# Whole weights for the first two groups behind each norm of a fused four-layer block stack

## The chip, the core and the metric

The kernel runs on one core of a Trainium2 chip. The metric is the device time of one execution in microseconds (us); the median of three runs is compared.

## The reference, cut to what matters

Two layers of one kind (FIRST: a three-branch mixer and a gated convolution feed-forward) are followed by two of another (SECOND: three attention-like branches and a squared-ReLU feed-forward). The width is 1024, the sequence 256, and all is in fp32. Each layer has two norms, and behind each stands a projection:

```python
def rms_norm(x, g):
    y = x * lax.rsqrt(jnp.mean(x * x, axis=-1, keepdims=True) + NORM_EPS)
    return y * g

for layer in range(2):                       # FIRST
    u = rms_norm(h, norm_mix_g[layer]);  p = u @ w_in[layer]
    ...                                      # three branches, gates
    h = h + merged @ w_o[layer]
    u = rms_norm(h, norm_ffn_g[layer]);  h = h + conv_glu(u, w_up[layer], ...)
h = rms_norm(h, norm_final_g)
for layer in range(2):                       # SECOND
    ... x @ w_in ... x = x + mix @ w_out
    h2 = rms_norm_2(x, g_mlp_norm)
    x = x + jnp.square(jax.nn.relu(h2 @ w_up)) @ w_down
```

The scale rsqrt(mean) is one number per token, so it can be applied to `h*g` before a projection or to the projection's result.

## The kernel before, in words

Activations lie transposed: `h` and `u` are 128 partitions x 8 k-tiles x 256 tokens. All weights come as one stream of 128x128 fp32 blocks. Four blocks are a piece (256 KB). SyncE loads pieces in order into `ring`, 8 pieces deep; a slot is refilled when TensorE has counted `pieces_used` past it. Before TensorE may use a piece, ScalarE rounds it into `hi_ring` (4 pieces deep, `hi.make`, line 1435), and GpSimd (line 1317) or VectorE (line 1999) writes the remainder over the piece itself (`ring_split`). `BY_VECTOR1` and `BY_VECTOR2` say which engine writes which remainder. A block then costs three matmuls of the reduced type fp32r (`mm3`): hi x hi, hi x lo and lo x hi. The activation is split likewise into `u_hi` (ScalarE, `norm_hi`) and `u_lo` (VectorE, `norm_parts`).

Each engine has one program written out by hand, in fixed order; semaphores join them. A projection is cut into groups of at most two 128-row output tiles, and each group accumulates in one of 8 PSUM banks that are used in turn (`groups1`, `groups2`).

There are eight norms: at the head, in the middle of each of the four layers (`norm2`), and between layers (`norm`). A norm goes so. The projection in front of it ends with five groups (`LAST_WO` or `LAST_D`). For each, VectorE adds the bank into `h` (`add_last`, line 1935), ScalarE squares the fresh part (`last_squares`), and VectorE adds the squares of the second and third group to those of the first (line 1939). TensorE then multiplies four tiles of squares by a matrix of ones in plain fp32 (`norm_total`): the sum over the features, in every partition. ScalarE takes Ln, Exp and a square (`guess_norm`), VectorE refines (`refine_norm`, lines 1897, 1890 and 1891) and writes `u` and `u_lo` part by part (lines 1961 and 1966). TensorE fills the time with eight or sixteen matmuls on ones (`keep_warm`) and then runs the first two groups behind the norm together (`project_first`): 32 blocks, k-tile by k-tile, so that it can start on the first part of `u`. At the end of the FIRST layers a second sum, over `h` times the final norm's gain (`gained`), is made as well, since two norms follow each other there.

The groups of the first pair are `A0` and `A1` (FIRST, mixer), `cq0` and `ckv` (SECOND, mixer), `U0` and `U1` (feed-forward). In the FIRST layers ScalarE reads them first, with a scale and bias for each row; in the SECOND feed-forward ScalarE applies Relu and VectorE squares.

## Time and profile before

| | us |
|---|---|
| median of 3 runs | 2051.21 |
| the runs | 2045.13, 2051.21, 2057.02 |
| profiled execution, its time | 2048.42 |
| its span, first to last instruction | 2046.5 |
| around the span | 1.92 |

TensorE is the busiest engine; its mean granted clock over the span is 0.959 of the full one. The share of busy time is an average over many stages, so the stretches around the eight norms are read by themselves.

### The profile page before, as it was taken

The page shows a single profiled execution, that of the slowest core. Times are in us where ns is not written, and L with a number is a line of the kernel's source. Part 1 is how long each engine was busy: PE and PEld are TensorE (multiplying, and loading weights), DVE is VectorE, ACT ScalarE, POOL GpSimd, SP SyncE. Part 2 cuts the span into 40 slices and gives each one's busy share as a digit, 9 for nine tenths or more (in the row PEclk, how much of TensorE's full clock was granted, in tenths as well). Part 3 has the DMA queues.
Part 4 walks back from the last instruction along what each step waited for, and adds up shares of the span by engine and source line. Part 5 has one row for each costly group of instructions (what it writes and reads, how often), then busy time and mean ns, then how long its engine had stood idle before and what let it go on. Part 6 is the DMA issues. An engine that isn't in the chain of part 4 may idle for free.

```text
span 2046.5 us, 44566 instructions
## 1 busy us (share of the span) xinstructions
PE 1883.6 (92%) x16390; PEld 1778.9 (87%) x16390; DVE 1293.0 (63%) x1943; ACT 1140.5 (56%) x1924; POOL 1037.9 (51%) x742
## 2 busy tenths in 40 slices
PE   8889889999999889888999999988899998879999
PEld 8778779999999778778999989866899997669999
DVE  3487725669913397824669963476786536777764
ACT  5653455456755654445557755665555457465544
POOL 5663449839986573448929985741200045411000
PEclk9999989999999999979999999997999999779999
DMA  6432015656665432005656664420366653205665
GB/s 208 122 103 71 23 39 158 176 145 186 188 187 164 124 114 74 23 22 154 176 151 179 187 173 133 150 89 21 112 183 202 193 166 113 72 17 154 186 193 173
DMA packets 146922, 271.20 MB, mean 133 GB/s; under 512 B 16433, under 2 KB 16946, under 8 KB 146738
## 3 DMA queue, kind: packets, MB, share of 16 engines
q1 hardware_dynamic: 145296, 264.97, 45.2%
q10 hardware_dynamic: 1442, 3.66, 0.5%
q8 instruction: 130, 2.13, 0.4%
q14 instruction: 54, 0.44, 0.1%
HBM read 267.52 MB, written 1.05 MB: 131 GB/s over the span
## 4 chain that ended last, share of the span: by engine, by line
PE 65%; DVE 15%; ACT 9%; POOL 8%; issue 3%; DMA 0%; ACTq 0%; DVEq 0%; SPq 0%
PE bank L649 63%; POOL ring_split L1317 8%; ACT arena L1351 7%; ACT hi_ring L1351 1%; PE bank L758 1%; DVE arena L1891 1%; DVE u L1961 1%; DVE arena L1890 1%; DVE arena L2062 1%; DVE arena L1975 1%; DVE arena L1974 0%; DVE arena L2109 0%; DVE arena L1973 0%; ACT L1351 0%; DVE arena L2464 0%
## 5 line engine op out<-in xcount | busy, mean ns | idle before, releaser
L1317 POOL TENSOR_TENSOR ring_split<-ring,hi_ring 128x512 fp32r<-128x512 f32 x682 | 969.1, 1449 | 736.7 <-ACT hi_ring L1351 730.9
L1351 ACT ACTIVATE hi_ring<-ring 128x512 fp32r<-128x512 f32 x1002 | 619.3, 630 | 555.1 <-PE bank L649 532.0
L649 PE MATMUL bank<-u_hi,hi_ring 128*128 128x256 f32 (+1 forms) x2480 | 676.1, 285 | 47.3 <-POOL ring_split L1317 39.7
L649 PE MATMUL bank<-u_split,hi_ring 128*128 128x256 f32 (+1 forms) x2480 | 665.4, 281 | 1.6 <-DVE u_split L1966 1.4
L649 PE MATMUL bank<-u_hi,ring_split 128*128 128x256 f32 (+1 forms) x2480 | 665.0, 281 | 0.0
L649 PEld LDWEIGHTS bank<-u_hi,hi_ring 128*128 128x128 f32 (+1 forms) x2480 | 452.3, 188 | 61.8 <-POOL ring_split L1317 41.1
L649 PEld LDWEIGHTS bank<-u_split,hi_ring 128*128 128x128 f32 (+1 forms) x2480 | 452.4, 188 | 4.0 <-DVE u_split L1966 2.4
L649 PEld LDWEIGHTS bank<-u_hi,ring_split 128*128 128x128 f32 (+1 forms) x2480 | 452.2, 188 | 0.9
L1999 DVE TENSOR_TENSOR ring_split<-ring,hi_ring 128x512 fp32r<-128x512 f32 x320 | 215.3, 694 | 111.9 <-ACT hi_ring L1351 108.1
L649 PE MATMUL bank<-arena 64*64 64x64 f32 (+6 forms) x3680 | 240.3, 255 | 14.6 <-DVE arena L2109 9.3
L649 PEld LDWEIGHTS bank<-arena 64*64 64x64 f32 (+3 forms) x3680 | 210.4, 155 | 49.5 <-issue 29.7
L649 PE MATMUL bank<-hidden_hi,hi_ring 128*128 128x256 f32 x864 | 241.9, 280 | 10.1 <-POOL ring_split L1317 10.1
L649 PE MATMUL bank<-hidden_lo,hi_ring 128*128 128x256 f32 x864 | 240.8, 279 | 0.0
L649 PE MATMUL bank<-hidden_hi,ring_split 128*128 128x256 f32 x864 | 240.8, 279 | 0.0
L1351 ACT ACTIVATE arena<-bank 128x512 f32<-128x512 f32 (+5 forms) x262 | 131.4, 502 | 144.6 <-PE bank L649 105.7
L1351 ACT ACTIVATE arena<-arena 128x1024 f32<-128x1024 f32 (+8 forms) x205 | 156.3, 762 | 38.8 <-DVE arena L2509 16.4
L649 PEld LDWEIGHTS bank<-hidden_hi,hi_ring 128*128 128x128 f32 x864 | 163.6, 189 | 11.8 <-issue 6.4
L649 PEld LDWEIGHTS bank<-hidden_lo,hi_ring 128*128 128x128 f32 x864 | 164.4, 190 | 0.0
L649 PEld LDWEIGHTS bank<-hidden_hi,ring_split 128*128 128x128 f32 x864 | 163.7, 189 | 0.0
L649 PE MATMUL bank<-arena,cst 128*128 128x256 f32 (+2 forms) x378 | 105.4, 424 | 13.6 <-ACT arena L1351 12.9
L1351 ACT ACTIVATE arena<-bank,par 128x256 f32<-128x256 f32 x140 | 75.1, 536 | 43.4 <-PE bank L649 40.2
L649 PEld LDWEIGHTS bank<-arena,cst 128*128 128x128 f32 (+2 forms) x378 | 72.1, 203 | 29.9 <-ACT arena L1351 16.6
(246 smaller groups left out, 2407.0 us busy)
## 6 DMA issues: line engine op xcount, KB each, us to landing
ring<-in_stream SPq DMA_DIRECT2D x1002, 256.0 KB, 2.8
par<-in_params ACTq DMA_DIRECT2D x3, 637.0 KB, 4.3
h<-in_x SPq DMA_DIRECT2D x4, 256.0 KB, 4.3
cst<-in_cst SPq DMA_DIRECT2D x1, 993.0 KB
out<-h ACTq DMA_DIRECT2D x3, 256.0 KB, 2.8
par<-in_params ACTq DMA_DIRECT2D x1, 633.0 KB, 8.3
out<-h ACTq DMA_DIRECT2D x2, 128.0 KB, 2.3
msk<-in_masks SPq DMA_DIRECT2D x1, 104.0 KB
```

The costliest lines, as they stand in the source:

```text
L649: ins = nc.tensor.matmul(o, l, r, start=start, stop=stop)
L758: ins = nc.tensor.transpose(bank[:, i * P:(i + 1) * P], a, ident)
L1317: G.tensor_tensor(ring_lo[:, c, :], ring[:, c, :], hi_ring[:, q % HI_RING, :].bitcast(F32), ALU.subtract).then_inc(lo_by_pool, 1)
L1351: return nc.scalar.activation(o, i, f, **kw)
L1890: C.link(V.scalar_tensor_tensor(sq, sq, -0.5, y, ALU.mult, ALU.mult))
L1891: C.link(V.scalar_tensor_tensor(buf, sq, 1.5, buf, ALU.add, ALU.mult))
L1961: ins = V.scalar_tensor_tensor(u[:, k, :], h[:, k, :], gain[:, k:k + 1], buf, ALU.mult, ALU.mult)
L1975: C.link(V.tensor_tensor(x_, x_, t, ALU.add))
L1999: V.tensor_tensor(ring_lo[:, c, :], ring[:, c, :], hi_ring[:, q % HI_RING, :].bitcast(F32), ALU.subtract).then_inc(lo_by_vector, 1)
L2062: C.link(V.scalar_tensor_tensor(v3(bonus, 4)[:, j, :], pa[:, j, :], p("r_k")[:, j:j + 1], v3(kmod, 4)[:, j, :], ALU.mult, ALU.mult))
```

## The change

The 32 blocks of each first pair (8 pieces, one filling of the ring) are no longer split. TensorE multiplies them whole, in plain fp32, straight from `ring`, as soon as they have landed (`project_whole`, `Weights.whole`). The activations of this pair are `h` times the norm's gain, without the norm's scale; VectorE writes them (`gained_part`) right behind each of the five adds into `h`. The sums for the norm are taken inside the pair, behind its first k-tile; VectorE now adds all five groups' squares, so that the sum takes two matmuls and not four. The matmuls on ones go; at the head 28 of them (128 columns each) stand where 12 and 16 stood. The scale is applied to the pair's result: VectorE multiplies the two banks in place (`rescale`, FIRST layers), into the tile that ScalarE wrote before (`cq0`, `ckv`), or together with the ReLU (`U0`, `U1`, SECOND layers). The third group is the first that reads the normed `u`. Pieces are numbered anew for the split ring, and ScalarE makes one split piece more behind each of the first two groups (`hi.more`).

```diff
-BY_VECTOR1 = {"A second", "WO", "U second"}
-BY_VECTOR2 = {"cq second", "WO", "U second", "D"} | {f"U{i}" for i in range(2, 16)}
+WHOLE1 = {"A first", "A second", "U first", "U second"}
+WHOLE2 = {"cq first", "cq second", "U first", "U second"}
+BY_VECTOR1 = {"WO"}
+BY_VECTOR2 = {"WO", "D"} | {f"U{i}" for i in range(2, 16)}
...
+    def whole(self, q):
+        p, at = q // PIECE, q % PIECE * P
+        if p >= self.seen:
+            self.pe.wait_ge(self.landed[p % RING], (p // RING + 1) * 16)
+            self.seen = p + 1
+        return self.ring[:, p % RING, at:at + P]
...
-                def project_first(names, first, warm, with_ones=0):
+                def project_whole(names, act, parts, beside, with_ones=0):
                     open_ = [B.open(pe, name) for name in names]
-                    keep_warm(open_[0], warm)
                     for _ in range(with_ones):
                         mm(open_[0][:, 0:P], ones, ones)
...
                     for k in range(KD):
+                        if k in starts:
+                            pe.wait_ge(S["gained_parts"], parts + starts.index(k) + 1)
+                        for t in range(4):
+                            end = k == KD - 1 and t % 2 == 1
+                            mm(open_[t // 2][:, t % 2 * T:(t % 2 + 1) * T], W.whole(q + 4 * k + t), act[:, k, :], k == 0 and t % 2 == 0, end, ...)
                         W.done(q + 4 * k + 3)
+                        beside(k)
...
-                def norm_total(name, act, which):
+                def norm_total(name, act, signal, n):
                     bank = B.open(pe, name)
-                    pe.wait_ge(S["sums_ready"], past["sums_ready"] + which + 1)
+                    pe.wait_ge(S[signal], n)
                     for i in range(2):
-                        mm(bank[:, 0:T], ones, act[:, i, :], i == 0, False)
-                    for i in (KD - 2, KD - 1):
-                        pe.wait_ge(S["squares_ready"], ...)
-                        mm(bank[:, 0:T], ones, act[:, i, :], False, i == KD - 1, ...)
+                        mm(bank[:, 0:T], ones, act[:, i, :], i == 0, i == 1, full=name if i else None)
...
-                norm_total("norm2", squares, 0)
-                project_first(("U0", "U1"), 5, 8)
+                def total2(k):
+                    if k == 0:
+                        norm_total("norm2", squares, "sums_ready", past["sums_ready"] + 1)
+                project_whole(("U0", "U1"), mid_whole1, past["gained_parts"], total2)
                 for i in range(2, 22):
-                    project(f"U{i}", 2, u_parts)
+                    project(f"U{i}", 2, u_parts, ready=normed(5) if i == 2 else None)
...
+            def gained_part(C, dst, gain, part_):
+                for k in range(part_.start, part_.stop):
+                    ins = V.tensor_scalar(dst[:, k, :], h[:, k, :], gain[:, k:k + 1], None, ALU.mult)
+                C.link(ins, S["gained_parts"])
...
# add_last, for each of the five parts j
                     C.link(V.tensor_tensor(o, o, bank[:, ...], ALU.add), S["h_ready"])
-                    if sums and j in (1, 2):
+                    if whole is not None and j:
                         dve.wait_ge(S["squares_ready"], past["squares_ready"] + 5 * which + j + 1)
-                        C.link(V.tensor_tensor(dst[:, 0:2, :], dst[:, 0:2, :], dst[:, 2 * j:2 * j + 2, :], ALU.add), ...)
+                        C.link(V.tensor_tensor(dst[:, into, :], dst[:, into, :], dst[:, part_, :], ALU.add), S["sums_ready"] if j == 4 else None)
+                    if whole is not None:
+                        gained_part(C, whole, gain, part_)
...
+            def rescale(C, B, names, factor):
+                for name in names:
+                    bank = B.wait(dve, name)
+                    C.link(V.tensor_tensor(v3(bank[:, :], 2), v3(bank[:, :], 2), spread(factor, 2), ALU.mult), S["raw_scaled"])
...
# SECOND feed-forward, groups U0 and U1
+                        C.link(V.scalar_tensor_tensor(v3(x_, 2), v3(bank[:, :], 2), 0.0, spread(dn, 2), ALU.max, ALU.mult))
...
# ScalarE, behind the groups 0 and 1 of the FIRST feed-forward
+                        if i < 2:
+                            hi.more()
```

## Rows read from the trace of the kernel before

**Rows 1.** The page's parts 1 and 4: engines, and the chain by engine.
```profile
PE 1883.6 (92%) x16390; PEld 1778.9 (87%) x16390; DVE 1293.0 (63%) x1943; ACT 1140.5 (56%) x1924; POOL 1037.9 (51%) x742
...
PE 65%; DVE 15%; ACT 9%; POOL 8%; issue 3%; DMA 0%; ACTq 0%; DVEq 0%; SPq 0%
```

**Rows 2.** The chain around the first layer's second norm: start, length, what.
```profile
424.89 8.92 PE bank L649 x69
...
433.90 0.48 ACT arena L1351
...
438.17 11.35 PE bank L649 x94
```

**Rows 3.** Windows, each from a projection's end to its first pair's end: length, engines' busy time.
```profile
2.78:29.20 26.42, 23.88 (x160) 23.09 (x160) 14.55 (x25) 13.28 (x23) 8.28 (x7) 0.94 0.70 244
431.91:449.58 17.67, 16.75 (x123) 15.74 (x121) 11.50 (x21) 9.45 (x18) 5.82 (x6) 1.00 0.41 120
630.16:648.12 17.96, 16.76 (x123) 15.76 (x122) 11.79 (x24) 9.44 (x18) 5.49 (x5) 1.00 0.42 118
1052.37:1069.95 17.58, 17.21 (x122) 15.87 (x121) 11.63 (x21) 9.43 (x18) 6.04 (x6) 1.00 0.45 121
1258.36:1280.98 22.62, 22.46 (x147) 20.56 (x146) 16.44 (x34) 11.28 (x22) 5.74 (x5) 1.00 0.31 95
1465.74:1484.42 18.68, 17.13 (x120) 15.71 (x121) 13.79 (x26) 10.38 (x20) 2.65 (x2) 1.00 0.36 113
1651.65:1669.33 17.68, 16.75 (x122) 15.75 (x121) 11.49 (x21) 9.44 (x18) 5.29 (x5) 1.00 0.45 120
```

**Rows 4.** TensorE's timeline in 431.91 to 449.58: start, length, what, records, idle before.
```profile
431.91 1.89 PE L649 MATMUL bank<-arena,cst 128*128 128x256 f32 x8
433.63 3.62 PE L649 MATMUL bank<-cst 128*128 128x256 f32 x16
438.17 0.74 PE L649 MATMUL bank<-u_hi,hi_ring 128*128 128x256 f32 x4 [0.92 <-ACT u_hi L1351]
```

**Rows 5.** Its weight loads under the matmuls on ones.
```profile
433.42 3.43 PEld L649 LDWEIGHTS bank<-cst 128*128 128x128 f32 x16
```

**Rows 6.** Groups of instructions by shape: busy us, mean ns, idle before.
```profile
L1935 DVE TENSOR_TENSOR h<-h,bank 128x256 f32<-128x256 f32 x16 | 6.7, 420 | 36.5 <-PE bank L649 36.1
...
L2038 DVE TENSOR_SCALAR arena<-arena,par 128x256 f32<-128x256 f32 x8 | 2.8, 353 | 0.5
...
L2049 DVE TENSOR_SCALAR arena<-arena,par 128x256 f32<-128x256 f32 x8 | 10.0, 1246 | 0.3
...
L1351 ACT ACTIVATE arena<-h 128x256 f32<-128x256 f32 x14 | 5.8, 415 | 13.9 <-DVE h L1935 13.9
```

**Rows 7.** VectorE's timeline at the end of the third layer's output projection.
```profile
1462.95 0.69 DVE L1935 TENSOR_TENSOR h<-h,bank 128x512 f32<-128x512 f32 x1
1464.34 1.60 DVE L1939 TENSOR_TENSOR arena<-arena 128x512 f32<-128x512 f32 x1 [0.70 <-ACT arena L1351]
1465.98 0.99 DVE L1935 TENSOR_TENSOR h<-h,bank 128x256 f32<-128x256 f32 x2
```

**Rows 8.** VectorE's timeline behind the norm between the two kinds of layers.
```profile
1276.49 0.68 DVE L1966 TENSOR_TENSOR u_split<-u,u_hi 128x512 fp32r<-128x512 f32 x1
```

**Rows 9.** TensorE's timeline at the head.
```profile
2.78 5.21 PE L770 MATMUL bank<-cst 128*128 128x128 f32 x24 [2.78 <-DMA cst<-in_cst]
...
10.39 3.73 PE L649 MATMUL bank<-cst 128*128 128x128 f32 x32
```

**Rows 10.** TensorE's timeline where it waits: in the first and the third layer.
```profile
65.38 0.42 PE L649 MATMUL bank<-u_hi,hi_ring 128*128 128x256 f32 x1 [3.40 <-POOL ring_split L1317]
...
455.86 0.38 PE L649 MATMUL bank<-u_hi,hi_ring 128*128 128x256 f32 x1 [1.88 <-POOL ring_split L1317]
...
1489.59 0.39 PE L649 MATMUL bank<-u_hi,hi_ring 128*128 128x256 f32 x1 [0.77 <-DVE ring_split L1999]
```

**Rows 11.** The window behind the longer of these waits; the clock stands third from the end.
```profile
65.40:69.60 4.20, 4.20 (x22) 3.79 (x24) 0.00 (x0) 0.63 (x1) 3.63 (x3) 0.59 0.21 62
```

More of the change, by code:

```diff
@@ L389, in groups2 @@
     g += ["bn", "ln", "mn0", "mn1"]
-    g += [*LAST_WO, "norm2"] + [f"U{i}" for i in range(16)] + [*LAST_D, "norm"]
+    g += [*LAST_WO, "U0", "U1", "norm2"] + [f"U{i}" for i in range(2, 16)] + [*LAST_D]
     return g
@@ L759, in turn @@
                     ins.then_inc(B.full_of(name), 1)
[L761 removed]
+                return mm, mm3, cut, after, keep_warm, project, project_whole, normed, project_rows, sums, total, norm_total, turn
             pe.wait_ge(ones_in, 16)
[L766 to L778 removed]
             for l in range(layers[0]):
```

253 lines of the change are left out of this document (134 added, 119 removed).

## The prediction

> **What bounds the kernel now.** I read the page first: TensorE is busy for 92% of the span, and the chain of work that ended last is TensorE for 65% of it [rows 1]. TensorE is thus the engine to relieve, but its busy time also holds the matmuls on ones, which do no work. So I then read the chain around one norm. It leaves TensorE at 433.81, when the sum over the squares is complete, passes through ScalarE and VectorE, and comes back at 438.17 with the first pair [rows 2]. For that long nothing useful can run on TensorE. The windows show what a norm costs in all: from the end of the projection in front of it to the end of the first pair behind it pass 17.67, 17.96, 17.58 and 17.68 us at four of the eight norms, 18.68 at the middle norms of both SECOND layers (one row stands for the two), 22.62 between the two kinds of layers and 26.42 at the head [rows 3]. The reader is to see that the pair itself takes only 11.41 of them (438.17 to 449.58, 96 matmuls of 0.119 each).
>
> **The matmuls.** A whole block is a plain fp32 matmul of 256 columns. The trace has this operation, with the same shape: the norm's four sums stand as eight records between 431.91 and 433.63, 0.43 us each, and eight matmuls on ones as sixteen records in 3.62 [rows 4]. Sixteen weight loads lie under those, 3.43 in all [rows 5], so loading doesn't add to 0.43 there. A pair of 32 whole blocks takes 32 x 0.4305 = 13.78, that is 2.37 more than now. In a middle norm the time between projection and pair is 6.26 now (431.91 to 438.17: four sums, eight matmuls on ones, a wait of 0.92 [rows 4]). Afterwards two sums are left of it, 0.86. A norm takes 13.78 + 0.86 = 14.64.
>
> The true price of one fp32 matmul can be had in another way. The Trainium skill, FP8 and Floating Point Precision, section TensorE Precision Notes, says that true fp32 goes through the array in four passes and the reduced form reads fp32 truncated. By this rule a whole block would be four of the 0.119 us passes, 0.476, against the 0.43 of the row, and the pair 15.2; the sum below would be 11.6 us smaller. The measurement of the same operation decides, and I take 0.43.
>
> **The four plain norms.** 17.67 - 14.64 = 3.03, and likewise 3.32, 2.94 and 3.04: together 12.3 us. This holds if nothing makes TensorE wait in the pair. What must be in time there: the pieces (8 of them fill the ring and have been loaded during the projection before), the parts of `h` times gain, and the sums. A part is one or two tensor-by-column multiplications of 128x256; the trace has them at 0.353 in one place and at 1.246 in another [rows 6]. Only the last part comes late, and TensorE needs it 12 us later. For the sums the last group takes add 0.42, square 0.415 and add 0.42 with 0.15 of gaps, 1.4 from the end of the projection [rows 6]; TensorE asks after the first k-tile, at 1.72. The norm's chain starts 0.9 later than now, and its last `u` part is ready some 14 us after the projection's end; the third group, the first to read `u`, starts at 14.64 and wants the last part 2.5 later. The new multiplication of the two banks by VectorE, 0.7 each, delays only readers that TensorE doesn't wait for soon. These edits cost nothing under that cover; without it each is paid in full, at most 1.4 per norm.
>
> **The two middle norms of the SECOND layers.** Here the five groups end close together. VectorE adds the third at 1462.95, waits 0.70 for its squares, adds them, and then does the last two groups' adds in one go [rows 7]. Afterwards each group is a chain of its own: add, wait for the square, add the square, write the part. From 1462.95 that is 1.39 + 0.7 + 0.7 for the third, 1.76 for the fourth and 1.4 for the fifth, and VectorE comes 0.7 late to it because of the earlier parts: the sums are ready at 1469.6. TensorE ends the projection at 1465.74 and asks at 1467.46; it waits 2.1. So 18.68 - 14.64 - 2.1 = 1.9, for two layers 3.9. The wait is the least certain term. Below it is zero; above it, with every part at 1.246 and the add at the 1.60 that the row shows, it is 7.5, and these two norms then lose 3.5 each. I take the lower durations: GpSimd, whose work lay beside the 1.60, has no pieces to split here any more.
>
> **Between the kinds of layers.** Pair and four sums are 15.5 in place of 22.62, but `u` isn't ready by then: its last part is done at 1277.17 [rows 8]. That moves by +0.9 (later sums), +0.45 (the product of two scales) and -1.3 (two remainders less between the parts): 1277.2. Two k-tiles of `cq1` follow, to 1277.9, where this group now ends 2.8 after 1280.98, at 1283.8. The gain is 5.9; with the slow VectorE durations 3, and 7.1 if TensorE alone decided.
>
> **The head.** The twelve opening matmuls take 5.0 (24 records in 5.21), the sixteen later ones 3.73 [rows 9]. Put in one row they are 8.7, and with 14.64 they come to 23.4 in place of 26.42: 3.0.
>
> **Behind the pair.** TensorE waits for split weights in the first group after the pair: 1.88 in both FIRST feed-forwards, 0.77 in both SECOND ones [rows 10], 5.3 in all. ScalarE gets to the fourth split piece only after the pair's results now. In the change this piece is made in front of the pair's end, since the whole pieces use none of the four places, and the next two are made between the first two results. I expect most of it to go, and take 4.
>
> **Sum.** 12.3 + 3.9 + 5.9 + 3.0 + 4 = 29.1 us. The profiled execution took 2048.42 (span 2046.5), so 2019.3 by that; the median of the runs shown is 2.8 higher. I predict 2021 as the median.
>
> **The rivals.** (a) *Part of it.* VectorE's added work falls into the serial parts: the waits behind the pair stay (-4), the wait in the SECOND middle norms takes its upper bound (-10.8), between the kinds only 3 is gained (-2.9). 11.4 us are left: 2039 against the median. For it speaks the 1.60 there [rows 7]; against it that GpSimd rests there. (b) *No gain.* What follows the pair is bound elsewhere, and takes back what came early: 2046 to 2051. Against it: in the chain TensorE goes on without a break for 11.35 us behind the start of the pair [rows 2], and no transfer or GpSimd wait is due at a fixed time. (c) *Slower.* Loading the whole weights is not hidden, because each block's weights are new while the ones are always the same. Then a block costs its two loads too, 0.43 + 0.43; 256 blocks would cost 110 us more, and the time would be 2129. It decides from 0.58 us per block on (the 29.1, and 10 more, over 256). [rows 5] speak against it: the ones are loaded again for every matmul, beneath the one before. (d) *Four passes of 0.119.* A whole block costs as much as four matmuls of the split pair, 0.476; 0.0455 more on 256 blocks leave 29.1 - 11.6 = 17.5 us, 2033. [rows 4] speak against it. It is what the skill's rule above would make.
>
> The clock is a fifth way. After a wait of 3.40 the granted clock was 0.59 over the next 4.2 us [rows 10, 11]: partly at the lower of its two levels, 1.2 GHz, where a matmul takes twice as long. The Trainium skill, TensorE: Matmul & The Clock Gate, section on the HAM clock gate, says likewise that the clock is throttled by default and that activity releases it; the change takes away matmuls that keep the engine active. By my sum the longest wait that the change leaves is 2.1, at two norms, so the sum stays. Were it the 7.5 of the bound, a few us of half clock would come on top at these two; this belongs to (a).
>
> **How the numbers follow.** Chances: the forecast (2011 to 2028) 0.64, (a) 0.18, (d) 0.03, (b) 0.08, (c) 0.07. A difference of 0.5%, about 10 us, is what a measurement of this kernel can tell from no change. Faster 0.85, same 0.08, slower 0.07. The forecast's own range comes from the bounds: everything at its best (5.3 behind the pair, no wait in the SECOND norms, 7.1 between the kinds) gives 36 us, 2012 to 2015; the runs shown lie 6 us to either side of their median. For 8 in 10 I add most of (a): 2010 to 2037.
>
> **What the profile after would show.** Windows from projection to pair's end of 14.6 at the four plain norms, 16.7 in the SECOND middle norms with one wait for VectorE behind the first four whole blocks, and a pair of 13.8 with no idle time in it. No wait above 0.5 in the group behind a pair. `cq1` starting 15.5 after the projection and waiting near its end for `u`. GpSimd with 32 pieces fewer, ScalarE with 64 fewer. The prediction is wrong if a whole block takes more than 0.45, if TensorE waits in the pair for a part or for the sums at the plain norms, or if waits of the size of the gain appear later in the same layer.

## The result and the profile after

The changed kernel takes 2040.73 us in the median against 2050.55 us for the kernel before: a ratio of 0.9946, 95% interval 0.9927 to 0.9966, so 7 to 15 us less where 29 were forecast. The profiled execution took 2041.09 us, its span is 2039.3. One execution of all those below, one of e3, was a slow one (2870.55 us at a granted clock of 0.575), and the ratio of e3 leaves it out.

The page of the changed kernel, its parts 1, 4 and 5 (the whole matmuls and their weight loads):

```profile
PE 1874.0 (92%) x15970; PEld 1760.3 (86%) x15970; DVE 1344.1 (66%) x2010; ACT 1095.0 (54%) x1852; POOL 985.5 (48%) x710
...
PE 51%; DVE 28%; POOL 8%; ACT 8%; issue 3%; DMA 0%; DVEq 0%; ACTq 0%; SPq 0%
...
L664 PE MATMUL bank<-arena,ring 128*128 128x256 f32 x512 | 113.3, 379 | 0.0
L664 PEld LDWEIGHTS bank<-arena,ring 128*128 128x128 f32 x512 | 96.7, 190 | 12.8
```

The reader is to see two things. The 256 whole blocks stand as 512 records without any idle time in front of them by this view, and their loads lie under them. And VectorE's share of the chain that ended last has gone from 15% to 28% [rows 1], which suggests that something behind the pairs now runs at VectorE's pace.

The windows of the changed kernel, each from a projection's end (at the head: from the first matmul on ones) to its pair's end, columns as in [rows 3]:

```profile
2.77:26.45 23.68, 23.68 (x124) 21.95 (x125) 12.69 (x23) 8.33 (x15) 3.95 (x4) 1.00 0.78 272
432.73:447.37 14.64, 14.64 (x71) 12.67 (x69) 11.32 (x18) 6.97 (x13) 4.82 (x4) 1.00 0.46 144
628.83:643.41 14.58, 14.58 (x71) 12.67 (x69) 11.31 (x18) 6.86 (x13) 4.89 (x4) 1.00 0.49 146
1051.27:1065.91 14.64, 14.64 (x71) 12.67 (x69) 11.32 (x18) 6.97 (x13) 5.16 (x4) 1.00 0.48 145
1259.07:1274.52 15.45, 15.45 (x75) 13.44 (x73) 12.25 (x24) 6.92 (x14) 3.23 (x3) 1.00 0.48 138
1466.70:1483.67 16.97, 14.72 (x71) 12.67 (x69) 13.07 (x29) 6.94 (x14) 0.00 (x0) 1.00 0.42 125
1650.31:1664.82 14.51, 14.51 (x70) 12.67 (x69) 11.24 (x18) 6.86 (x13) 4.98 (x4) 1.00 0.50 147
1849.43:1866.40 16.97, 14.73 (x70) 12.67 (x69) 13.16 (x29) 7.06 (x14) 0.00 (x0) 1.00 0.41 124
```

These are the windows that the prediction gave: 14.6 (forecast 14.64), 15.45 (15.5), 16.97 (16.7) and 23.68 (23.4). Against [rows 3] they are 2.74, 3.03, 3.38, 2.94, 7.17, 1.71, 3.17 and 1.71 us shorter, together 25.9. So nearly all of the gain arrives at the pair's end, and the time was lost again behind it. GpSimd's column shows one cause to come: 3 to 5 us of work in six of the eight windows, which the prediction did not count. In the middle norms of the SECOND layers, where the prediction had it at rest, it did rest (0.00).

Where it went is read from the stretches between the windows, from a pair's end to the next projection's end. Each kernel has two profiled executions (the second are e9 and e10 below); the times are the differences of the starts of TensorE's first matmuls behind each boundary, in e10 to about 0.1:

| stretch | before | before, second | after | after, second | means' difference |
|---|---|---|---|---|---|
| mixer 1 | 402.7 | 402.5 | 406.3 | 403.1 | +2.1 |
| feed-forward 1 | 180.6 | 180.6 | 181.5 | 183.4 | +1.8 |
| mixer 2 | 404.3 | 405.3 | 407.9 | 405.2 | +1.8 |
| feed-forward 2 (last FIRST layer) | 188.4 | 189.9 | 193.2 | 193.4 | +4.1 |
| mixer 3 | 184.8 | 188.1 | 192.2 | 192.1 | +5.7 |
| feed-forward 3 | 167.2 | 167.8 | 166.6 | 170.0 | +0.8 |
| mixer 4 | 188.4 | 188.1 | 184.6 | 184.3 | -3.8 |
| feed-forward 4 | 167.2 | 167.2 | 170.0 | 170.0 | +2.7 |

The sum is +15.2, and 25.9 - 15.2 = 10.7 us lies between the differences of the medians, 9.8 here and 11.2 with e9. A stretch alone repeats only to some 3 us (see below); the waits in it repeat to a few tenths. The head of the kernel before does not repeat that well either: in e10 the pair was read 1.1 us earlier (28.16 in place of 29.28), while [rows 3] show the first execution's head at a granted clock of 0.94. So about 1 us of the head's 2.74 is chance. TensorE's timeline of the changed kernel, the waits that stand for the losses (start, length, what, records, idle before and who ended it):

```profile
29.36 0.38 PE L664 MATMUL bank<-u_hi,hi_ring 128*128 128x256 f32 x1 [1.15 <-DVE u_split L1996]
457.48 0.39 PE L664 MATMUL bank<-u_hi,hi_ring 128*128 128x256 f32 x1 [0.74 <-POOL ring_split L1322]
459.74 0.39 PE L664 MATMUL bank<-u_hi,hi_ring 128*128 128x256 f32 x1 [0.57 <-POOL ring_split L1322]
571.35 0.36 PE L664 MATMUL bank<-hidden_hi,hi_ring 128*128 128x256 f32 x1 [3.92 <-POOL ring_split L1322]
1231.77 0.58 PE L664 MATMUL bank<-hidden_hi,hi_ring 128*128 128x256 f32 x1 [5.19 <-POOL ring_split L1322]
1277.53 0.38 PE L664 MATMUL bank<-u_hi,hi_ring 128*128 128x256 f32 x1 [1.95 <-DVE u_split L1996]
1280.97 0.58 PE L664 MATMUL bank<-u_hi,hi_ring 128*128 128x256 f32 x1 [2.49 <-DVE u_split L1996]
1470.83 1.10 PE L664 MATMUL bank<-arena,cst 128*128 128x256 f32 x4 [2.25 <-DVE arena L1967]
```

The same waits of the kernel before, where it had them, in its down projections:

```profile
572.13 0.36 PE L649 MATMUL bank<-hidden_hi,hi_ring 128*128 128x256 f32 x1 [2.86 <-POOL ring_split L1317]
1232.15 0.38 PE L649 MATMUL bank<-hidden_hi,hi_ring 128*128 128x256 f32 x1 [2.86 <-POOL ring_split L1317]
```

The last line of the first fence is the wait for the sums that the prediction had at 2.1. The two at 457.48 and 459.74 are what is left of 1.88 [rows 10]. The others are new or longer.

Two of these places cost more than their idle time, since TensorE's granted clock fell there. These are windows behind the wait of 3.92 and around the second wait of `cq1` in the changed kernel (length, TensorE's busy time and records, granted clock), then the same places in the kernel before:

```profile
571.40:575.40 4.00, 4.00 (x21) 0.57 0.27 79
1278.60:1285.40 6.80, 4.43 (x21) 0.51 0.16 43
```
```profile
572.20:576.20 4.00, 4.00 (x34) 1.00 0.39 128
1281.00:1287.80 6.80, 6.80 (x60) 1.00 0.60 191
```

In 4 us 21 matmuls were started where 34 were before: the clock was near its lower level of 1.2 GHz behind an idle time of 3.92, and at the full level behind one of 2.86. By the 13 missing matmuls of 0.118 that is an estimated 1.5 us in feed-forward 1, and by the 4.43 us for 21 matmuls some 1.9 between the kinds. e9 shows the same two drops (0.57 and 0.51). The length of one wait does not settle it: in feed-forward 2 of the kernel before the clock was 0.75 over the 6.8 us behind a wait of 2.86. VectorE and GpSimd beside a norm (the second layer's first) show how the late `u` comes about:

```profile
638.11 2.68 POOL L1322 TENSOR_TENSOR ring_split<-ring,hi_ring 128x512 fp32r<-128x512 f32 x2 [2.04 <-ACT hi_ring L1356]
```
```profile
637.75 0.42 DVE L1996 TENSOR_TENSOR u_split<-u,u_hi 128x256 fp32r<-128x256 f32 x1
638.21 2.85 DVE L1991 SCALAR_TENSOR_TENSOR u<-h,par,rn 128x256 f32<-128x256 f32 x2
...
645.63 1.43 DVE L2004 TENSOR_TENSOR bank<-bank,rn 128x512 f32<-128x512 f32 x2
```

Two instructions that take 0.88 us together elsewhere take 2.85 while GpSimd makes two remainders. The last part of `u` is ready at 645.1, 16.3 us behind the projection's end (the prediction said some 14), and only then comes the rescaling of the two banks, which ScalarE waits for.

### The profile page after: what moved, and what is told of

It reads as the page before. It is cut to its first block, busy times and chain, and to the rows that moved or that the text cites. A ratio compares the mean times of both kernels' runs of the same rounds, so it can differ in the third digit from the quotient of the medians.

```text
span 2039.3 us, 43660 instructions
## 1 busy us (share of the span) xinstructions
PE 1874.0 (92%) x15970; PEld 1760.3 (86%) x15970; DVE 1344.1 (66%) x2010; ACT 1095.0 (54%) x1852; POOL 985.5 (48%) x710
## 3 DMA queue, kind: packets, MB, share of 16 engines
q10 hardware_dynamic: 1442, 3.66, 0.5%
q8 instruction: 127, 2.08, 0.4%
## 4 chain that ended last, share of the span: by engine, by line
PE 51%; DVE 28%; POOL 8%; ACT 8%; issue 3%; DMA 0%; DVEq 0%; ACTq 0%; SPq 0%
PE bank L664 50%; POOL ring_split L1322 8%; ACT arena L1356 6%; DVE arena L2428 4%; DVE hidden_lo L1901 3%; DVE hidden_hi L1900 2%; DVE arena L2434 2%; DVE u_split L1996 1%; ACT hi_ring L1356 1%; PE bank L772 1%; DVE u L1991 1%; DVE arena L1908 1%; DVE arena L1907 1%; DVE arena L2103 1%; DVE arena L2011 1%
## 5 line engine op out<-in xcount | busy, mean ns | idle before, releaser
L1322 POOL TENSOR_TENSOR ring_split<-ring,hi_ring 128x512 fp32r<-128x512 f32 x650 | 917.4, 1439 | 756.1 <-ACT hi_ring L1356 752.9
L1356 ACT ACTIVATE hi_ring<-ring 128x512 fp32r<-128x512 f32 x938 | 580.1, 630 | 553.7 <-PE bank L664 516.8
L664 PE MATMUL bank<-u_hi,hi_ring 128*128 128x256 f32 (+1 forms) x2224 | 635.5, 286 | 47.4 <-POOL ring_split L1322 41.5
L664 PE MATMUL bank<-u_split,hi_ring 128*128 128x256 f32 (+1 forms) x2224 | 622.8, 280 | 0.0
L664 PE MATMUL bank<-u_hi,ring_split 128*128 128x256 f32 (+1 forms) x2224 | 622.3, 280 | 0.0
L664 PEld LDWEIGHTS bank<-u_hi,hi_ring 128*128 128x128 f32 (+1 forms) x2224 | 416.2, 187 | 61.8 <-POOL ring_split L1322 43.3
L664 PEld LDWEIGHTS bank<-u_split,hi_ring 128*128 128x128 f32 (+1 forms) x2224 | 416.2, 187 | 1.7
L1356 ACT ACTIVATE arena<-arena 128x1024 f32<-128x1024 f32 (+8 forms) x205 | 156.2, 762 | 39.4 <-DVE arena L2553 16.4
L664 PE MATMUL bank<-arena,cst 128*128 128x256 f32 (+4 forms) x350 | 98.0, 424 | 16.8 <-ACT arena L1356 12.3
L664 PE MATMUL bank<-arena,ring 128*128 128x256 f32 x512 | 113.3, 379 | 0.0
L664 PEld LDWEIGHTS bank<-arena,ring 128*128 128x128 f32 x512 | 96.7, 190 | 12.8
```

The lines of the kernel that those rows point to most:

```text
L664: ins = nc.tensor.matmul(o, l, r, start=start, stop=stop)
L1322: G.tensor_tensor(ring_lo[:, c, :], ring[:, c, :], hi_ring[:, s % HI_RING, :].bitcast(F32), ALU.subtract).then_inc(lo_by_pool, 1)
L1356: return nc.scalar.activation(o, i, f, **kw)
```

## The experiments

Four theories were set against each other. A: VectorE stands still beside GpSimd, and its order holds other queues. B: the readers of the pair wait for the rescaling. C: what follows the pair is paced elsewhere, whatever happens at the norm. D: part of the differences is chance.

**e1_angles_first.** The product of the gains and the first part's work go behind the angles:

```diff
-                    if last and j == 0:
-                        C.link(V.tensor_tensor(gains, ...))
...
+                    if last and j == 0:
+                        angles(C, B)
+                        continue
+                    if last and j == 1:
+                        C.link(V.tensor_tensor(gains, ...))
+                        gained_part(C, whole, gain, PARTS[0])
```

> In the last layer of the first kind, VectorE computes the angles of the rotary tables ahead of the new work on the down projection's first group (the product of the two gains and two parts of h times gain), which is done with the second group's parts. Theory A (VectorE's order holds ScalarE's queue): the second group's addition to h comes 2 to 3 us earlier, ScalarE goes on earlier with the split pieces behind its square, and TensorE's wait of 5.19 us for a remainder of GpSimd in the down projection falls to about 2.9, as before the change. The stretch from the end of the pair in front of the feed-forward to the end of its down projection, 193.2 us in the changed kernel, becomes 189 to 191; the whole is 2 to 4 us below the changed kernel. Rival (GpSimd sets the pace of that down projection whatever VectorE does): the wait stays near 5 us or turns up a few pieces later, and the stretch stays above 192.5.

Measured: 2036.4 us, ratio 0.9931 (0.9908 to 0.9955). Feed-forward 2 takes 187.3 us in place of 193.2 and 193.4. In the changed kernel ScalarE stood waiting for the add behind the angles; in e1 TensorE's wait is back at 2.70:

```profile
1224.49 0.63 ACT L1356 ACTIVATE arena<-h 128x512 f32<-128x512 f32 x1 [3.73 <-DVE h L1962]
```
```profile
1217.00 0.38 PE L664 MATMUL bank<-hidden_hi,hi_ring 128*128 128x256 f32 x1 [2.70 <-POOL ring_split L1322]
```

The queue is the mechanism of this wait: VectorE's new work delays an add into `h`, ScalarE's square waits for the add, the split pieces stand behind the square in ScalarE's order, GpSimd waits for the pieces, and TensorE for GpSimd. The name in the wait is GpSimd's, the cause is two engines further back. Theory A holds here, but the loss that the edit takes away is 2.5 us (the wait; 2.67 to 2.70 is left of it in e5, e6 and e12 too, which carry the same edit, and 5.2 stays in e2, e3, e7 and e8, which don't; e11, which doesn't either, has 3.85), not the whole 5.9 by which the stretch is shorter. The other 3.3 lie in front of the down projection, where the edit changes nothing: e1's up projection ran at another pace. The same stretch of it in e1 and in the changed kernel (length, TensorE's busy time and records):

```profile
1100.00:1140.00 40.00, 40.00 (x354) 1.00 0.65 195
```
```profile
1110.00:1150.00 40.00, 40.00 (x342) 1.00 0.63 187
```

Over these 40 us the matmuls start every 0.114 us in e1 and every 0.118 in the changed kernel; e9 below has more on the two paces.

**e2_third_by_vector.** Three remainders of the third group change engine:

```diff
-[(f"A{i}", 16) for i in range(2, 7)]
+[("A2 early", 12), ("A2 late", 4)] + [(f"A{i}", 16) for i in range(3, 7)]
...
-BY_VECTOR1 = {"WO"}
+BY_VECTOR1 = {"WO", "A2 early", "U2 early"}
-BY_VECTOR2 = {"WO", "D"} | ...
+BY_VECTOR2 = {"WO", "D", "cq1", "kpe early"} | ...
```

> The remainders of the first three pieces of the third group (the first group that reads the norm's activations) are VectorE's own, between its parts, in place of GpSimd's. Theory A (a VectorE instruction with two operands in SBUF stands still while GpSimd subtracts): the parts fall back from 1.2 to 2.9 us to 0.4 to 0.9, the last part of u comes 1 to 2 us earlier at every norm in spite of three remainders of 0.69 in between; cq1's two waits between the kinds of layers (1.95 and 2.49 us) shrink to 2 or less together, A2's of 1.15 in the head goes, and the whole is 4 to 8 us below the changed kernel, near 2033. Rival B (the readers of the pair wait for the rescaling of its two banks, which still stands last): the waits in A2 and cq1 shrink, yet the two mixers of the first kind stay at 406 to 408 us from pair's end to the output projection's end, and the gain is that of cq1 alone, about 3. Rival C (what follows is paced elsewhere): the whole within 1.5 us of the changed kernel.

Measured: 2032.8 us, ratio 0.9905 (0.9883 to 0.9928). The same norm as above, in VectorE's timeline:

```profile
631.12 0.88 DVE L1991 SCALAR_TENSOR_TENSOR u<-h,par,rn 128x256 f32<-128x256 f32 x2
632.04 0.42 DVE L1996 TENSOR_TENSOR u_split<-u,u_hi 128x256 fp32r<-128x256 f32 x1
632.50 0.88 DVE L1991 SCALAR_TENSOR_TENSOR u<-h,par,rn 128x256 f32<-128x256 f32 x2
...
638.21 0.68 DVE L1996 TENSOR_TENSOR u_split<-u,u_hi 128x512 fp32r<-128x512 f32 x1
```

The parts are at 0.42 to 0.88 again, and `u` is ready at 638.9, 14.7 behind the projection's end (624.16) in place of 16.3. A's durations are right. Its total was met, 2033, but the stretches don't bear it all out: feed-forwards 1 and 2 are 1 to 2 us shorter (180.6, 191.2), the window between the kinds became longer (16.4 in place of 15.45), cq1 still waits 0.57 and 2.63, now for VectorE's own remainders, and the rest lies in the mixers (402.9 and 401.2), which vary by as much.

**e4_before_second_by_gpsimd.** The converse, in the kernel before:

```diff
-BY_VECTOR1 = {"A second", "WO", "U second"}
+BY_VECTOR1 = {"WO"}
-BY_VECTOR2 = {"cq second", "WO", "U second", "D"} | ...
+BY_VECTOR2 = {"WO", "D"} | ...
```

> The kernel before the change, with one difference: the remainders of the pair's second half (and of the same pieces in the second kind) are made by GpSimd in place of VectorE, so that GpSimd works beside the norm's parts as it does in the changed kernel. Theory A (shared access to SBUF stretches the parts): u's parts take 1.2 to 2.9 us where GpSimd subtracts, and since this pair reads u at once, it ends 1 to 3 us later at the norms: from projection to pair's end 18.5 to 20.5 in place of 17.6 at the plain norms, the whole 6 to 20 us above the kernel before. Rivals B and C (GpSimd's work beside the parts is harmless): windows of 17.6 to 18, the whole within 3 us of the kernel before, or faster since VectorE has four remainders of 0.69 less between its parts.

Measured: 2058.5 us, ratio 1.0027 (1.0011 to 1.0044), some 6 us slower. GpSimd's and VectorE's timelines at the second layer's first norm:

```profile
636.76 3.22 POOL L1317 TENSOR_TENSOR ring_split<-ring,hi_ring 128x512 fp32r<-128x512 f32 x2 [4.00 <-ACT hi_ring L1351]
```
```profile
637.43 2.83 DVE L1961 SCALAR_TENSOR_TENSOR u<-h,par,rn 128x256 f32<-128x256 f32 x2
```

It is the same 2.83, without any whole weight in the kernel: who makes the remainders is enough. The Trainium skill, SBUF — State Buffer, section Who interferes with whom, says that a VectorE instruction with two inputs in SBUF contends with a GpSimd instruction that reads SBUF, since its second input comes through the read interface that the two share, and that the shared ports are an exclusive lock; these rows agree that the two contend (2.83 and 2.85 where 0.88 is the duration alone). The windows of the seven norms behind a projection became 0.7 to 1.2 us longer, less than forecast, and together 6.4, which is the size of the whole loss.

**e3_no_rescale.** In the FIRST layers the pair's banks are left as they are, and ScalarE needn't wait:

```diff
-                rescale(C, B, ("A0", "A1"), rn[:])
-                rescale(C, B, ("U0", "U1"), tmp)
...
+                dve.sem_inc(S["raw_scaled"], 2)
                 norm_parts(...)
...
```

> In the layers of the first kind the two banks of the pair are not multiplied by the norm's factor (the output is then not the reference's: A0, A1, U0 and U1 stay unnormed), and ScalarE may read them as soon as TensorE has written them. Theory B (readers wait for the rescaling): the first reading in the head comes at 26.5 to 27 us in place of 31.4, the two mixers of the first kind take 2 to 4 us less each from the pair's end (406.3 and 407.9 us in the changed kernel), the two feed-forwards about 1 less each; the whole 5 to 9 us below the changed kernel. Theory A (VectorE beside GpSimd): the 1.4 us of the rescaling itself and not more at each of the four norms, at most 3 us in all since A2's waits for u stay. Rival C (the mixers are paced by GpSimd's and VectorE's chains further on): the mixers within 1 us, the whole within 2.

Measured: 2036.8 us, ratio 0.9925 (0.9902 to 0.9949). The feed-forwards are 2.2 and 2.1 us shorter (179.2 and 191.1); the mixers (405.1 and 407.0) are not. ScalarE's first reading behind the pair of feed-forward 1, in the changed kernel (the pair ends at 447.37) and in e3 (445.31):

```profile
449.86 1.16 ACT L1356 ACTIVATE arena<-bank,par 128x256 f32<-128x256 f32 x2 [2.60 <-DVE bank L2004]
451.20 0.63 ACT L1356 ACTIVATE hi_ring<-ring 128x512 fp32r<-128x512 f32 x1 [0.17 <-ACT arena L1356]
```
```profile
445.83 1.17 ACT L1356 ACTIVATE arena<-bank,par 128x256 f32<-128x256 f32 x2 [0.51 <-PE bank L664]
447.23 0.63 ACT L1356 ACTIVATE hi_ring<-ring 128x512 fp32r<-128x512 f32 x1 [0.23 <-PE bank L664]
```

The reading comes 2.5 us behind the pair's end, and the next split piece stands behind the reading: 3.8 us against 1.9. That is why the wait behind the pair did not go (0.74 and 0.57 are left of 1.88, one group later). B holds for the feed-forwards, with twice the size of about 1 us that it was given there, and not for the mixers (in the head the first reading came at 29.0, where 26.5 to 27 was expected). The wait of 3.92 in feed-forward 1's down projection is unchanged in e3, so it does not come from the rescaling.

**e7_gained_twice.** `gained_part` runs its loop twice, linked:

```diff
+                for i in range(2):
                     for k in range(part_.start, part_.stop):
                         ins = V.tensor_scalar(dst[:, k, :], ...)
-                C.link(ins, S["gained_parts"])
+                    C.link(ins, S["gained_parts"] if i else None)
```

> The changed kernel with each multiplication of h by the gain done twice, 2.8 us more of VectorE's time at each of the seven norms behind a projection and in the head if each takes 0.35. Theory (this work lies beside the projections and costs nothing but in the one place where VectorE is late, the last down projection of the first kind): 1 to 4 us above the changed kernel, 2042 to 2045 if that has 2041. Rival 1 (no place is sensitive): within 1 us. Rival 2 (VectorE's added work is paid at each norm): 10 us or more above the changed kernel, with the wait for the sums in the middle norms of the second kind above 3 us.

Measured: 2048.2 us, ratio 1.0024 (1.0002 to 1.0045). That is 8 us above the changed kernel's median, which was measured beside other executions of the kernel before, and 14 to 16 by the ratios. The expectation of 1 to 4 was too low; rival 2's 10 or more may be right in size, but the loss is not paid at each norm. The wait for the sums in the middle norms of the SECOND layers goes from 2.25 to 3.66, with more waits beside it (their windows from 16.97 to 19.9 and 19.8); the other windows grow by 0.3 at most:

```profile
1468.00 2.05 PE L664 MATMUL bank<-arena,cst 128*128 128x256 f32 x4 [3.66 <-DVE arena L1968]
```

In these two windows all of the added 2.8 us is on the path, in the others nearly nothing is; where the rest of the loss lies was not located.

**e8_head_alone.** The head's sums before the pair, and the first piece that waits for a transfer later in ScalarE's order:

```diff
                     for _ in range(with_ones):
                         mm(open_[0][:, 0:P], ones, ones)
+                    if with_ones:
+                        beside(0)
...
-            hi.make(RING + 1)
```

> The changed kernel with the head's two edits alone (the sums before the pair; the first piece that waits for a transfer behind the first two parts of u). Theory (the head's gain of 2.8 us at the pair's end is lost because u comes late for A2): the last part of u comes 3 us earlier, A2's wait of 1.15 us for u goes, the first reading of the pair comes at 28 to 29 us in place of 31.4, and the first mixer is 1.5 to 3 us shorter than the 406 and 401 us seen with this kernel's head. Rival (the mixer's later chains give the gain back): A2's wait goes but TensorE's wait near 64 us for a GpSimd remainder grows by as much.

Measured: 2037.6 us, ratio 0.9955 (0.9939 to 0.997). No wait for `u` is left in A2; TensorE's first wait is at 62.09, where the kernel before had it at 65.38 [rows 10] and, in e10, at 64.28. From the pair's end to this wait pass some 36 us in both of these and in e8, and 37.9 and 38.4 in the two executions of the changed kernel, so in e8 the head's gain has come through, and the wait itself has not grown (3.40). The first reading of the pair comes at 28.1 in place of 31.4:

```profile
28.08 0.98 ACT L1359 ACTIVATE arena<-bank,par 128x256 f32<-128x256 f32 x2 [2.20 <-DVE bank L2005]
```
```profile
62.09 0.58 PE L664 MATMUL bank<-u_hi,hi_ring 128*128 128x256 f32 x1 [3.40 <-POOL ring_split L1325]
```

With both edits, the sums and the piece moved together, the head's loss of some 2 us is gone; which of the two did it was not tested. Yet the first mixer took 405.9 us and ended at 431.76, with the kernel before (431.91): the gain was lost between 245 and 285 us, in the steps of the local attention that e9 shows.

**e5_angles_and_third** (e1 and e2 together) and **e6_cq1_whole_head** (e5 with the head of e8, and cq1 whole):

```diff
-WHOLE2 = {"cq first", "cq second", ...}
+WHOLE2 = {"cq first", "cq second", "cq1", ...}
...
-                project("cq1", 1, u_parts, ready=normed(0))
+                    mm(bank[:, 0:T], W.whole(q + k), next_whole[:, k, :], k == 0, k == KD - 1, ...)
```

> The two edits of e1_angles_first and e2_third_by_vector together. If they remove two different losses (VectorE's order in the last down projection of the first kind; VectorE beside GpSimd at each norm), the gains add: 3 and 8 us below the changed kernel, a ratio of 0.988 to 0.991 to the kernel before, and TensorE's wait of 5.2 us in that down projection at 3 or less. If both took away the same loss, or if other chains take over, the ratio stays at 0.990 to 0.992.

> As e5_angles_and_third, and two edits more. cq1's eight blocks are whole too (the third group between the kinds and at the second norm of the second kind no longer reads u), its bank is scaled by VectorE with the two others; and in the head the sums are added up before the pair in place of behind its first rows, and ScalarE splits the first piece that must wait for a transfer only behind the first two parts of u. Theory (u comes too late for the third group, in the head because ScalarE's queue stands behind a transfer and the sums are late, between the kinds because of the long chain in front of u): cq1 costs 0.6 us more by itself but its two waits (1.95 and 2.49, 3.2 together in e2) go or move to kpe at under 1.5; the head's parts of u start 1.7 us earlier, u_hi's wait for the transfer (2.1 to 2.6 us of VectorE's time) goes; the whole 3 to 6 us below e5. Rival (the mixers behind the head and between the kinds are paced by chains that start elsewhere): within 1.5 us of e5.

Measured: 2034.4 us (0.9941, 0.9919 to 0.9962) and 2033.9 us (0.9944, 0.9923 to 0.9966). The gains did not add. In e6 cq1's waits only moved to kpe:

```profile
1264.39 0.36 PE L664 MATMUL bank<-u_hi,hi_ring 128*128 128x256 f32 x1 [2.34 <-DVE ring_split L2044]
```

From projection's end to the next projection's end the third mixer took 210.2 us with cq1 whole and 206.0 in e5, which is the same as e2 and e12 there (209.3 in both), against 207.6 in the changed kernel. So a whole cq1 gained nothing that can be told from chance. That between the kinds the chain in front of `u` decides, and not what TensorE does beside it, fits the wait that moved, but no run shows it alone.

**e9_changed_again** and **e10_before_again.** The two kernels, unaltered.

> The changed kernel once more, unaltered: its second profiled execution. Theory D (the lengths of the two mixers of the first kind and of the down projections differ by chance from one execution to the next: in the mixers with the number of steps of the local attention that run at TensorE's lower clock, some 4 us each; in a down projection with a pace of 0.113 or 0.118 us for a matmul): the windows from projection to pair's end repeat within 0.1 us (14.5 to 14.6, 15.45, 17.0), A2's and cq1's waits for u repeat within 0.5, the wait of about 5.2 us in the last down projection of the first kind too, but the mixers (406.3 and 407.9 us) and the down projections of the second kind come out up to 9 and 3.4 us different. Rival (these lengths belong to the kernel's code): the mixers within 1 us of 406.3 and 407.9, the same number of steps at the lower clock (2 and a part, and 4).

> The kernel before the change once more, unaltered. Theory D: the windows at the norms repeat within 0.1 us, the mixers of the first kind (402.7 and 404.3 us) come out anywhere from 396 to 409, with the number of steps at the lower clock; without those steps the first mixer is 392 to 395, 3 to 5 below that of the changed kernel, and the second within 3 of it. Rival: 402.7 and 404.3 within 1 us.

Measured: 2037.5 us, ratio 0.9957 (0.993 to 0.9984), and one execution of 2053.7. The windows behind a projection repeat within 0.02, the head's within 0.3, and the waits within 0.35 (1.15 at A2 became 0.83; 4.07, 5.16, 2.08 and 2.44 for the four large ones). The mixers came out 3.2 and 2.6 us shorter than in the first execution, and feed-forward 3 3.3 longer; the kernel before repeated within 1.0 (402.5 and 405.3), as the rival had it, though with other steps at the lower clock. Two such steps in the second mixer of the changed kernel (the four transposes of a step are one line, 0.66 at the full clock and 1.11 at the half), then the window of the first of them (length, TensorE's busy time, granted clock), and the same window in e9:

```profile
868.87 1.11 PE L772 MATMUL bank<-cst,arena 128*128 128x128 f32 x4 [1.75 <-DVE arena L2253]
881.43 1.11 PE L772 MATMUL bank<-cst,arena 128*128 128x128 f32 x4 [2.54 <-DVE arena L2253]
```
```profile
868.00:881.00 13.00, 10.03 (x40) 0.53 0.00 0
```
```profile
867.90:877.40 9.50, 6.99 (x40) 0.82 0.00 0
```

The same step took 12.6 us with the clock at 0.53, near the lower level of 1.2 GHz, and 9.5 at 0.82. Each mixer of the FIRST layers has three or four such steps, and in each execution another number of them is slow, so that e1 and the changed kernel, the same up to the last FIRST layer's down projection, differ by 4.9 us in the first mixer (401.4 and 406.3). D holds for the mixers of the changed kernel, whose code did not change between these executions; in the kernel before, two executions are too few to see the spread.

The other lottery is the pace of the SECOND down projections, the same stretch in the first and the second execution:

```profile
1565.00:1640.00 75.00, 75.00 (x665) 1.00 0.67 202
```
```profile
1565.00:1640.00 75.00, 75.00 (x639) 1.00 0.64 187
```

At a granted clock of 1.00 in both, the same matmuls start every 0.113 us or every 0.118. Over a down projection that is 86.9 or 90.3 us; within one, the pace held in every trace but that of e7. The up projections and those of the FIRST layers have the two paces too, and the table above holds them: feed-forward 1's down projection ran at 0.118 in both executions of the kernel before and at 0.113 in the first of the changed kernel (342 and 356 records in the same 40 us). At one pace its stretch is 180.6 before and 183.4 after, a loss of 2.8 and not of 1.8.

**e11_warm_turns.** Matmuls on ones in the waits before those transposes (13, 5 and 5):

```diff
-                    pe.wait_ge(S["probs_ready"], past["probs_ready"] + i + 1)
-                    turn(f"CP{b}", [...])
+                    turn(f"CP{b}", [...], (0, 13, 5, 5, 0, 0)[i], (S["probs_ready"], ...))
```

> The changed kernel with matmuls on ones in the waits in front of three transposes of the local attention in the mixers of the first kind (13 in a wait of 6.1 us, 5 and 5 in waits of 2.5 us), which write the bank that the transpose then fills. Theory D (these steps run at the lower clock because TensorE stood idle before them): the transposes take 0.66 us in place of 1.11 in all, the steps between them 8.0 in place of 11.5 to 12.6, the mixers come to 397 to 399 and 391 to 394 us, the whole 8 to 16 us below the changed kernel, near 2028, and the times spread less. Rival (the clock falls for reasons that these matmuls don't touch, or they delay what waits behind them): the steps stay at 1.11 and the mixers at 401 to 410, the whole within 3 us of the changed kernel or above it.

Measured: 2042.7 us, ratio 0.9981 (0.9962 to 1.0), and the mixers took 406.4 and 412.0. But the edit does not put the matmuls where the expectation has them: they stand one transpose too early. The 13 (26 records) came in front of a transpose that had waited 0.60 us, the wait of 6.11 got 5 of them and kept 2.52 us of idle time, and the last of the waits of 2.54 got none. The changed kernel's two transposes, then e11's 13 and the transpose behind the longer wait:

```profile
239.85 0.66 PE L772 MATMUL bank<-cst,arena 128*128 128x128 f32 x4 [0.60 <-DVE arena L2253]
253.22 1.11 PE L772 MATMUL bank<-cst,arena 128*128 128x128 f32 x4 [6.11 <-DVE arena L2253]
```
```profile
235.72 5.88 PE L664 MATMUL bank<-cst 128*128 128x256 f32 x26
253.09 1.11 PE L775 MATMUL bank<-cst,arena 128*128 128x128 f32 x4 [2.52 <-DVE arena L2256]
```

A clock of 1.00 from 241 to 253 us, the last 2.52 of them idle, was followed by 0.51 over the next 14:

```profile
241.00:253.00 12.00, 9.57 (x89) 1.00 0.00 1
253.00:267.00 14.00, 13.91 (x50) 0.51 0.00 1
```

So theory D's account of why these steps are slow was neither shown nor refuted, and part of the added work lay where TensorE had no wait to fill. That these steps run at one level or the other is shown; what sets the level there is not.

**e12_all_repairs.** The edits of e1, e2, e8 and e11 together.

> The changed kernel with all repairs but cq1's: the angles ahead of the new work, the third group's first remainders by VectorE, the head's sums before the pair and its first late piece behind the first parts of u, and the matmuls on ones of e11_warm_turns. If the losses are those named so far, they add: the head's gain of 3 stays (first mixer 394 to 396 us from the pair's end), the last down projection of the first kind 3 to 5 shorter, u earlier at each norm; with a clock that holds, 2020 us or less, a ratio of 0.983 to 0.988 to the kernel before. If the warm matmuls do nothing: 2032 to 2035 as in e5 and e6. If the repairs hinder each other: above 2035.

Measured: 2035.1 us, ratio 0.9943 (0.992 to 0.9966). The parts of it that are local show (no wait of 5 us in feed-forward 2, 187.6 us), the sum doesn't: its first mixer took 411.5 us. Since e12 carries e11's matmuls, 13 of them again in the wrong place, it does not tell whether the other repairs add; e5 and e6, without them, show no sum either.

The medians of the repaired kernels e2, e5, e6 and e12 are 2033 to 2035 us, those of the changed kernel 2040.7 and 2037.5, those of the kernel before between 2046.5 and 2052.8 in the four comparisons. The ratios are those to go by, since the kernel before moved by 6 us between the comparisons: 0.9905 for e2, 0.9941 to 0.9944 for the other three, 0.9946 and 0.9957 for the changed kernel. In the comparison that has both, e12 is 2.4 us below e9. So the repairs bring 0 to 8 us more, most of it inside the intervals, and which of the four is best can't be told.

## Why the prediction was wrong, by its own steps

- **The matmuls.** Right: 13.8 us a pair, no idle time in front of it, loads hidden. Rivals (c) and (d) are out; a block takes 0.43, not four passes of 0.119.
- **The eight norms, at the pair's end.** Right: 12.5 came at the plain norms (forecast 12.3), 3.4 at the SECOND middle norms (3.9, the wait for the sums 2.25 where 2.1 was forecast), 7.2 between the kinds (7.1 if TensorE alone decides), and 2.7 at the head (3.0), of which about 1 is chance.
- **"These edits cost nothing under that cover", and the rescaling that "delays only readers that TensorE doesn't wait for soon".** This step failed. ScalarE reads the pair, and the split pieces that TensorE needs stand behind that reading in ScalarE's order. It costs 2 us in each FIRST feed-forward (e3). At the head the reading is late as well, but there the late `u` comes first: of 2.74 us at the pair's end 0.3 were left 11 us later (the same matmul starts at 37.44 before and 37.18 after), and e8 gives them back.
- **`u` some 14 us behind the projection.** It came 16.3 behind. The prediction said of the SECOND middle norms that GpSimd "has no pieces to split here any more", which held (0.00 us there), but it took VectorE's lower durations at the other six norms as well. There the third group's pieces are GpSimd's and fall into VectorE's parts, which they stretch to 2.8 us for two (e2, e4). At the plain norms TensorE did not wait for `u` itself; the late `u` puts off the rescaling behind it.
- **Between the kinds.** Of the 7.2 us at the pair's end 0.8 were left when cq1 ended, where 5.9 was forecast. `u` was done 22.6 us behind the projection, not at 18.8: VectorE came to its first part at 11.0 in place of 8.9, and took 11.6 in place of 9.9. That GpSimd's work is a part is shown (21.1 in e2 and e5), the rest is the longer chain.
- **Behind the pair: 4.** The waits fell by 0.57 and 0.44 in the FIRST feed-forwards (1.31 and 1.44 are left of 1.88) and by 0.77 twice in the SECOND ones, where they are gone, so 2.6 came. But in the FIRST feed-forwards the down projection then waited longer: 3.92 in place of 2.86 in feed-forward 1. ScalarE waits there for a VectorE instruction that starts 2.6 us behind the down projection's start in place of 1.5, and GpSimd for ScalarE. e3 has the same 2.6 and 3.92, so the rescaling is not the cause, and the cause stays open.
- **The clock, "so the sum stays".** This rested on a longest wait of 2.1. The change left waits of 3.92 and of 1.95 and 2.49 close together, and the granted clock behind them was 0.57 and 0.51 where it was 1.00 before: an estimated 1.5 and 1.9 us.
- **The angles.** Not in the sum at all: the edit to `add_last` puts work ahead of them, and 2.5 us were lost there (e1).

In sum: of the 25.9 us at the pairs' ends the four places named took 2.1 (mixer 1), 1.8 and 4.1 (feed-forwards 1 and 2) and 5.7 (mixer 3), by the means of the table; 12.2 are left. The other four stretches add up to +1.5, and each of them moves by 3 us or so between executions that don't differ there; 10.7 remain; the two ratios, 0.9946 and 0.9957, are 9 to 11 us. How the 13.7 of the four places divide is shown where an edit took a loss away (some 2 at the head, 2 in each FIRST feed-forward, 2.5 at the angles) and read from the traces for the rest; no kernel with several losses repaired together got them all back in its time (e5, e6). Of the rivals, (b), that what follows takes back what came early, is the one that was true in part, by queues and not by a bound elsewhere. That (a) had 2039 is luck: of its three terms the waits behind the pair fell by 2.6 and the wait in the SECOND middle norms stayed at 2.25, and only the third, between the kinds, came true, and by more. In the SECOND feed-forwards, where VectorE has GpSimd to itself and no rescaling holds ScalarE, the gain stayed but for the chance in the down projections' pace.

## What to carry to other kernels

A gain at one wait is only worth what the next engine in order lets through: for each added instruction ask what stands behind it in its own queue, and behind the instruction that waits for it, two engines on. When a change of ownership moves work to an idle engine, look at what the two engines share. Compare stretches and waits, not one execution's totals: here windows behind a projection repeat to 0.02 us, waits to 0.35, and a mixer of one and the same code only to 3 to 5. A stretch can also be shorter by the pace of its matmuls alone: in e1 that was 3.3 of 5.9 us.

## What the runs showed of the hardware that was not expected

- The same reduced-precision matmuls of 256 columns, back to back at a granted clock of 1.00, start every 0.113 us in some executions and every 0.118 in others, a difference of 3.4 us over one down projection. One kernel shows both, in an up projection as well (e1). What chooses is open.
- TensorE's granted clock was 0.57 behind an idle time of 3.92 us and 1.00 behind one of 2.86 at the same place of the program.
- TensorE's clock fell to 0.51 behind 12 us at 1.00 in which it was busy for 9.6 and idle for the last 2.5 (e11), and was 0.51 over the next 14 us although TensorE was busy for 13.9 of them.
- A pair of VectorE's `u` instructions takes 0.88 us alone and up to 2.85 beside GpSimd. Its multiplication by a column (one tensor and a scalar for each row) is stretched too, from 0.35 to 1.46. Its add of a PSUM bank into `h` is not: 0.69 at most for 512 columns, with GpSimd at work or at rest.
